# Projections by channel quarters with kept partial sums, row-sum modulation and split waits for the weights' parts

### Which function is being tuned?

```python
def layer(x, cond, ...):                      # D_MODEL 2048, D_FF 5632, 8 + 8 heads, all float32
    sh1, sc1, g1, sh2, sc2, g2 = split(silu(cond) @ w_mod + b_mod, 6)
    z = (x * (1 + sc1) + sh1) @ w_in          # columns: na q, k, v (1024 each), q_lat 512, kv_lat 512, k_rope 64
    q = rmsnorm(q_lat) @ w_q_b                # 8 heads x (128 nope + 64 rope)
    c_kv = rmsnorm(kv_lat); k_nope, v_m = split(c_kv @ w_kv_b)
    o_na  = neighbourhood_attention(na_q, na_k, na_v, cached k, v, bias table)
    o_mla = attend([q_nope, rope(q_rope)], [k_nope, rope(k_rope)], v_m)   # latent keys and cached context
    x = layernorm(ALPHA * x + g1 * (concat(o_na, o_mla) @ w_o))
    h = x * (1 + sc2) + sh2
    gate, up = split(h @ w_gu)
    return layernorm(ALPHA * x + g2 * ((silu(gate) * up) @ w_down))
# outputs: y for both kinds of token, and the context tokens' na k, na v, c_kv, k_rope
```

### What does the change do?

- The projections of `w_in` all run by channel quarters. For quarter g the chunks `k`, `q`, `v` (both halves), `kv` and `ql` of that quarter are used together, in two sets that share the PSUM banks. At each change of set the partial sums are copied out by ScalarE or added to the kept ones by VectorE. After each quarter of the first three, 8 modulation chunks have been spread between its 8 weight chunks.
- The modulation chunks are laid out by output column on the partitions, and SiLU(cond) is spread over all partitions, so that VectorE makes one instruction of 2048 columns a chunk with a row sum; TensorE's folds are gone, and the three modulation chunks that TensorE took go to VectorE too.
- The last four modulation chunks are streamed around the first norm. The chunk of `kr` is half as long, and its 16 products with a separate low part become part of the other 32.
- TensorE waits for a half's high part, makes the two products with it, and waits for the low part only before the third.
- The probabilities are scaled by ScalarE and turned by a transpose, where TensorE multiplied them with a diagonal that VectorE made. The mask of the second attention is in the keys' 65th row, no product of its own. Its output alternates between two banks.
- The rows of gains and gates are made from three-part columns, turned and copied by TensorE with a selection matrix, where VectorE made diagonals.
- Additions of the bias, `x1` and the last quarter of the output go from GpSimd to VectorE.
- In HBM the rows of the weight chunks lie 8704 bytes apart, not 8192.

```diff
+LATE_MODS = 4
+ROW_PITCH = 2048 + 128
...
+SETS = (("k", 0), ("k", 1), ("q", 1), ("v", 1)), (("kv", 0), ("v", 0), ("ql", 0), ("q", 0))
+SEGMENTS = ((0, 0), (1, 2), (3, 3)), ((0, 1), (2, 3))
+MODS_AFTER = (2, 1, 0, 0, 2, 2, 0, 1), (3, 2, 0, 0, 1, 1, 0, 1), (2, 1, 0, 0, 2, 2, 0, 1)
+SAVED_WITH = {"k": "main", "kv": "main", "v": "v", "q": "q", "ql": "l"}
+
+
+def quad_chunks(g):
+    first = 0 if g in (0, 2) else 1
+    todo = [("w", name, half, g) for which in (first, 1 - first) for name, half in SETS[which]]
+    if g == 3:
+        todo.insert(6, ("w", "kr", 0, 0))
+    return todo
+
+
+def set_of(name, half):
+    return 0 if (name, half) in SETS[0] else 1
+
+
+def segment_of(name, half, g):
+    return [n for n, (a, b) in enumerate(SEGMENTS[set_of(name, half)]) if a <= g <= b][0]
+
+
+def nth_save(name, half, g):
+    return (1, 3, 5)[segment_of(name, half, g)] if set_of(name, half) == 0 else (2, 4)[segment_of(name, half, g)]
+
+
+def evictions(g, todo, n):
+
+    order = [(g, s) for s in todo]
+    if g and n < 2:
+        order = [(g - 1, s) for s in quad_chunks(g - 1)[-2:]] + order
+        n += 2
+    if n < 2:
+        return []
+    q, s = order[n - 2]
+    name, half = s[1:3]
+    if name == "kr" or q != SEGMENTS[set_of(name, half)][segment_of(name, half, q)][1]:
+        return []
+    if name == "k" and half == 0:
+        return []
+    return [("save", SAVED_WITH[name], 1 + segment_of(name, half, q) if name == "ql" else nth_save(name, half, q))]
...
+    S += [("modcol", 0), ("h", 0, 0)]
+    for g in range(3):
+        todo = quad_chunks(g)
+        for n, (s, mods_after) in enumerate(zip(todo, MODS_AFTER[g])):
+            S.append(s)
+            if n == 0:
+                S.append(("h", g, 1))
+            S.extend(evictions(g, todo, n))
+            take(mods_after)
+        S += [("modcol", g + 1), ("h", g + 1, 0)]
+
+    todo = quad_chunks(3)
+    rest = []
+    extra = {("q", 0): [("kvnorm", 0)], ("k", 0): [("kvnorm", 1)], ("k", 1): [("kvnorm", 2)], ("kr", 0): [("caches",)],
+             ("q", 1): [("kr_swap",)], ("v", 1): [("qlnorm",), ("kr_rope",)]}
+    S += [todo[0], ("h", 3, 1)]
+    for n, s in enumerate(todo):
+        rest += [s] if n else []
+        rest += evictions(3, todo, n) + extra.get(s[1:3], [])
+    rest += [("turn_ckv",), ("save", "q", 5), ("turn_ql",), ("ql_evac",), ("save", "v", 5), ("ckv_evac",),
+             ("turn_q", 0), ("qT_evac", 0), ("turn_q", 1), ("qT_evac", 1)]
...
+    S += [("turn_h",), ("w", "gu", 0, 0), ("wo_evac", 3)]
+    take(1)
+    S += [("ln1",), ("h2", 0), ("h2", 1), ("w", "gu", 0, 1)]
+    take(1)
+    S += [("h2", 2), ("h2", 3)]
+    take(1)
+    S += [("w", "gu", 0, 2)]
+    take(1)
+    S += [("modcol", NGROUPS - 1)]
...
-            def gemv(s):
+            def row_sum(s):
 
                 g, i = s[1:]
-                n, m = AT[s], 4 * SUMS[s]
+                n, w = AT[s], raw[:, AT[s] % SLOTS, :]
                 dve.wait_ge(loaded[n % SLOTS], 16 * (n // SLOTS + 1))
-                if i == 0 and g >= 2:
-
-                    dve.wait_ge(folded, g - 1)
-                for x in range(4):
-                    cols = slice(x % 2 * 512, (x % 2 + 1) * 512)
-                    w, a, c = raw[:, n % SLOTS, x * 512:(x + 1) * 512], acc[:, g % 2, cols], conds[:, 2 * i + x // 2:2 * i + x // 2 + 1]
-                    if i == 0 and x < 2:
-                        ins = W.tensor_scalar(a, w, c, None, ALU.mult)
-                    else:
-
-                        dve.wait_ge(mod_acc, m + x - 1)
-                        ins = W.scalar_tensor_tensor(out=a, in0=w, scalar=c, in1=a, op0=ALU.mult, op1=ALU.add)
-                    ins.then_inc(mod_acc, 1)
+                W.scalar_tensor_tensor(out=w, in0=w, scalar=1.0, in1=condb[:, :], op0=ALU.mult, op1=ALU.mult,
+                                       accum_out=msum[:, 8 * g + i:8 * g + i + 1]).then_inc(mod_summed, 1)
...
-                own.link(W.reciprocal(rs[:, m % 2, 1:2], rs[:, m % 2, 0:1]))
-                W.tensor_scalar(diag2[:, m % 2, :], idt[:, :], rs[:, m % 2, 1:2], None, ALU.mult).then_inc(diag_ready, 1)
+                    dve.wait_ge(prob_ready, m - 1)
+                W.reciprocal(rs[:, m % 2, 1:2], rs[:, m % 2, 0:1]).then_inc(inv_ready, 1)
...
+                elif s[0] == "soft":
+                    m = s[1]
+                    act.wait_ge(inv_ready, m + 1)
+                    A(probs(m), probs(m), ACT.Copy, scale=rs[:, m % 2, 1:2]).then_inc(prob_ready, 1)
...
+                elif s[0] == "save":
+                    which, n = s[1:]
+                    if which == "main" and n == 1:
+                        for b in (0, 2):
+                            act.wait_ge(w_used, used_after("k", b // 2, 0))
+                            A(kpart[:, 2 * b:2 * b + 4, :].rearrange("p h c -> p (h c)"), bank_pair(b), ACT.Copy).then_inc(main_saved, 1)
...
+                    if which == "main" and n == 3:
+                        for b in (0, 2):
+                            dve.wait_ge(w_used, used_after("k", b // 2, 2))
+                            part = kpart[:, 2 * b:2 * b + 4, :].rearrange("p h c -> p (h c)")
+                            W.tensor_tensor(part, bank_pair(b), part, ALU.add).then_inc(main_saved, 1)
...
+                elif s[0] == "bias":
+                    h, b = s[1], s[1] % 2
+                    dve.wait_ge(rpb_in[b], 16 * (h // 2 + 1))
+                    if h < 2:
+                        dve.wait_ge(krc_in, 48)
+                        W.tensor_copy(bias[:, b, 2 * P:], mna[:, 2 * P:])
+                    else:
+
+                        dve.wait_ge(bias_used, h - 1)
+                    for k0, c0, w in ((0, WC // 2, OWN_COLS), (P, 0, WC // 2), (P + P // 2, WIN_COLS - WC // 2, WC // 2)):
+                        keys = slice(k0, k0 + ROWS * w)
+                        table = rpbr[:, b, c0:c0 + ROWS * NRPB].rearrange("p (r c) -> p r c", c=NRPB)[:, :, 0:w]
+                        ins = W.tensor_tensor(bias[:, b, keys].rearrange("p (r c) -> p r c", c=w), table,
+                                              mna[:, keys].rearrange("p (r c) -> p r c", c=w), ALU.add)
+                    ins.then_inc(bias_ready, 1)
...
+                elif s[0] == "x1":
+                    c = s[1]
+                    cols = slice(c * 512, (c + 1) * 512)
+                    dve.wait_ge(xn_ready, 4)
+                    dve.wait_ge(row_ready, 6)
+                    own.link(W.tensor_tensor(x1[:, cols], xs[:, cols], ROW_G[:, cols], ALU.mult))
+                    W.tensor_tensor(x1[:, cols], x1[:, cols], ROW_B[:, cols], ALU.add).then_inc(x1_ready, 1)
...
-                    pe.wait_ge(lo_ready, m + 1)
+                    pe.wait_ge(lo_ready if name == "kr" else hi_ready, m + 1)
...
+                                mm(ps[bank + t][:, :], token_tile(t, 0, kb + kk), hi[:, w], start=first and kk == 0, stop=False)
+                                mm(ps[bank + t][:, :], token_tile(t, 1, kb + kk), hi[:, w], start=False, stop=False)
+                        pe.wait_ge(lo_ready, m + 1)
+                        for t in range(tiles):
+                            for kk in range(2):
+                                w = slice(kk * 512, (kk + 1) * 512)
+                                ins = mm(ps[bank + t][:, :], token_tile(t, 0, kb + kk), lo[:, w], start=False, stop=last and kk == 1)
...
+                            mm(out, xh[:, kb + kk, :], hi[:, w], start=first and kk == 0, stop=False)
+                            mm(out, low, hi[:, w], start=False, stop=False)
+                        pe.wait_ge(lo_ready, m + 1)
+                        for kk in range(2):
+                            w = slice(kk * 512, (kk + 1) * 512)
+                            ins = mm(out, xh[:, kb + kk, :], lo[:, w], start=False, stop=last and kk == 1)
...
-                        ins = mm(pt_psum(m)[:, k * P:(k + 1) * P], probs(m)[:, k * P:(k + 1) * P], diag2[:, m % 2, :],
-                                 start=True, stop=True)
+                        ins = turn(pt_psum(m)[:, k * P:(k + 1) * P], probs(m)[:, k * P:(k + 1) * P], idt[:, :])
...
-                    g = s[1]
-                    pe.wait_ge(mod_acc, 4 * (SUMS["mod", g, 7] + 1))
-                    if g >= 1:
-                        pe.wait_ge(modcol_ready, g)
-                    if g == 4:
-
-                        pe.wait_ge(kr_ready, 1)
-
-                    begun = ("mod", g, 6) in PE_MODS
-                    for j in range(8):
-                        ins = mm(ps[6][:, j:j + 1], acc[:, g % 2, j * P:(j + 1) * P], ones[:, 0:1],
-                                 start=not begun, stop=j == 7 or not begun)
-                    ins.then_inc(folded, 1)
...
-                    for x in range(2):
-                        ins = mm(ps[row_banks(r, half) + x][:, :], ones[:, :], (diag if r else diag0)[:, n % 2, x * 512:(x + 1) * 512], start=True, stop=True)
+                    for k in range(8):
```

(96 more changed lines are left out.)

452 lines of the change are left out of this document (245 added, 207 removed).

### What does the profiler show before the change?

One profiled execution on the slowest core, in us unless ns is written; L12 is line 12 of the kernel. 1 busy time (PEld: TensorE's weight loads), 2 busy tenths in 40 slices (PEclk: granted clock), 3 DMA queues, 4 the chain that ended last, 5 costly groups with the idle time before them and its releaser, 6 DMA issues.

```text
span 1005.7 us, 10323 instructions; the slowest of 8 cores (994.9 to 1005.7 us)
## 1 busy us (share of the span) xinstructions
PE 852.3 (85%) x3902; PEld 676.1 (67%) x3902; DVE 791.2 (79%) x969; ACT 491.4 (49%) x589; POOL 41.4 (4%) x64
## 2 busy tenths in 40 slices
PE   0197697799989788898889799998999999999994
PEld 0176576697877678855567577776777777776773
DVE  3777777778776788869669888889888888887886
ACT  0223223523344433222156767675777776666663
POOL 1000000040000110000000000004000000000001
PEclk9996897899998899989779999999999999999998
DMA  8999999999997998878689979997999999999992
GB/s 273 345 332 305 345 338 312 329 308 328 335 324 273 313 333 298 266 274 273 208 272 319 307 245 341 341 334 255 321 337 341 340 329 339 339 337 333 335 335 106
DMA packets 44482, 309.68 MB, mean 308 GB/s; under 512 B 5648, under 2 KB 5776, under 8 KB 7440
## 3 DMA queue, kind: packets, MB, share of 16 engines
q1 hardware_dynamic: 41616, 298.87, 88.8%
q0 software_dynamic: 2240, 10.00, 3.1%
q10 hardware_dynamic: 576, 0.15, 0.1%
HBM read 306.61 MB, written 2.39 MB: 307 GB/s over the span
## 4 chain that ended last, share of the span: by engine, by line
DMA 43%; DVE 24%; PE 22%; ACT 8%; issue 3%; SPq 0%; DVEq 0%
DMA raw<-in_wstream 43%; DVE wlo L704 11%; DVE acc L723 8%; ACT whi L530 5%; PE banks L930 5%; PE banks L932 5%; PE banks L931 5%; PE banks L1114 1%; PE banks L1090 1%; PE banks L1089 1%; PE banks L1149 1%; PE banks L1203 1%; ACT xg L567 1%; ACT hx L570 1%; DVE mx L742 0%
## 5 line engine op out<-in xcount | busy, mean ns | idle before, releaser
L530 ACT ACTIVATE whi<-raw 128x1024 fp32r<-128x1024 f32 x370 | 377.6, 1056 | 354.7 <-DMA raw<-in_wstream 317.7
L704 DVE TENSOR_TENSOR wlo<-raw,whi 128x1024 fp32r<-128x1024 f32 x370 | 445.9, 1244 | 108.3 <-ACT whi L530 104.4
L723 DVE SCALAR_TENSOR_TENSOR acc<-raw,conds,acc 128x512 f32<-128x512 f32 x348 | 237.8, 748 | 28.7 <-DMA raw<-in_wstream 28.6
L930 PE MATMUL banks<-whi,h2h 128*128 128x512 f32 x352 | 146.0, 415 | 8.7 <-DVE wlo L704 7.2
L932 PE MATMUL banks<-whi,h2l 128*128 128x512 f32 x352 | 140.4, 399 | 0.0
L931 PE MATMUL banks<-wlo,h2h 128*128 128x512 f32 x352 | 139.9, 397 | 0.0
L930 PE MATMUL banks<-whi,hx 128*128 128x512 f32 x176 | 75.5, 429 | 31.0 <-DVE hx L815 20.1
L930 PEld LDWEIGHTS banks<-whi,h2h 128*128 128x128 f32 x352 | 66.7, 190 | 30.6 <-DVE wlo L704 11.9
L930 PE MATMUL banks<-whi,fh 128*128 128x512 f32 x176 | 71.8, 408 | 8.5 <-DVE wlo L704 8.2
L931 PEld LDWEIGHTS banks<-wlo,h2h 128*128 128x128 f32 x352 | 66.9, 190 | 17.4 <-issue 2.4
L932 PEld LDWEIGHTS banks<-whi,h2l 128*128 128x128 f32 x352 | 66.7, 190 | 16.2
(11 more groups left out here) (188 smaller groups left out, 1051.3 us busy)
## 6 DMA issues: line engine op xcount, KB each, us to landing
raw<-in_wstream SPq DMA_DIRECT2D x284, 1024.0 KB, 8.8
xg<-in_xkeys POOLq DMA_DIRECT2D x4, 1024.0 KB, 13.0
rpbr<-in_rpb POOLq DMA_DIRECT2D x8, 144.0 KB, 7.2
xs<-in_xown POOLq DMA_DIRECT2D x1, 1024.0 KB, 11.0
out_y<-xs SPq DMA_DIRECT2D x4, 256.0 KB, 2.2
ropek<-in_rope_keys POOLq DMA_DIRECT2D x1, 512.0 KB, 12.7
V<-in_vc POOLq DMA_DIRECT2D x1, 512.0 KB, 18.2
KTt<-in_kcT POOLq DMA_DIRECT2D x1, 512.0 KB, 9.7
```

The costliest lines, as they stand in the source:

```text
L530: A(whi[:, m % HALVES, :], raw[:, n % SLOTS, x * 1024:(x + 1) * 1024], ACT.Copy).then_inc(hi_ready, 1)
L704: W.tensor_tensor(wlo[:, m % HALVES, :], raw[:, n % SLOTS, x * 1024:(x + 1) * 1024], whi[:, m % HALVES, :].bitcast(f32), ALU.subtract).the ...
L723: ins = W.scalar_tensor_tensor(out=a, in0=w, scalar=c, in1=a, op0=ALU.mult, op1=ALU.add)
L930: mm(out, ah, bh, start=first, stop=False)
```

### What were the times without the change?

| | |
|---|---|
| time of three runs | 1003.92, 1038.80, 1055.26 us (median 1038.8) |
| profiled execution, its own time | 1007.52 us |
| its span, slowest of 8 cores (range) | 1005.7 us (994.9 to 1005.7) |
| TensorE busy | 852.3 us (85%) |
| VectorE busy | 791.2 us (79%) |
| ScalarE busy | 491.4 us (49%) |
| GpSimd busy | 41.4 us (4%) |
| moved by DMA | 309.68 MB, mean 308 GB/s |
| stream of weights | 284 issues of 1024.0 KB, 8.8 us from issue to landing |
| chain that ended last | DMA 43%, VectorE 24%, TensorE 22%, ScalarE 8% |

### Did it help?

The edit saved 4.4% of the run time.

The changed kernel takes 960.74 us (median; 959.98 to 965.20), against 1003.92 and 1007.89 us for the kernel before: a ratio of 0.956, 95% interval 0.950 to 0.962. The profiled execution took 965.20 us, its span is 963.4 us on the slowest core.

A forecast was written before the change was run, and what follows sets the result against it. The prediction took the weight stream as the bound, waiting in places for VectorE; gains of 10, 12, 18, 10, 4 and 1.5 us, 55 us in all, led from 1007.5 to 952 us, 8 times in 10 between 922 and 988.

The forecast's parts named there:

- The stream bounds the kernel and rests where the steps stand densest, and there the gain lies: Weight stream waits for buffers between 320 and 600 us; 12 us off 320 to 440, 18 us off 440 to 520.
- VectorE gets 65 us lighter, and this is what frees the stream: Modulation: 2.25 us a chunk instead of 2.99, on 93 chunks; 65 us less VectorE work after TensorE's three chunks.
- TensorE loses its folds: Modulation: TensorE loses the folds, on which the chain stood several times; no size given.
- 10 us off the first 320 us: Start of the kernel, up to 320 us: 10 us won, at about 335 GB/s where the work allows.
- 10 us off 520 to 600 us, with modulation chunks around the norm: Stretch from 520 to 600 us: 10 us won with modulation chunks streamed around the norm.
- Early high parts give little late in the kernel: Last 400 us: early high parts give little, as the stream already runs near its rate there.
- 4 us later in the kernel: After 600 us: 4 us won, besides 1.5 us for the half chunk.
- The other side: ScalarE in the probabilities' chain, and the pitch: Bank hand-overs with ScalarE stall TensorE, or the 8704-byte pitch costs 35 us atop a halved gain: 1015 us; slower 0.06.

The follow-up runs named there:

- two close relatives of it: The changed kernel with TensorE waiting for the low part first, and the changed kernel with the attention's old scaling and one output bank: ratio 0.959 each.
- VectorE's old price: The kernel before with row sums, no folds, and a 512-column multiplication by 1.0 on VectorE before each row sum: ratio 0.977 (0.973 to 0.981), 986.2 us.

### Why was the prediction right in its sum and wrong in its cause?

The forecast was 952 us, faster, with a range of 922 to 988; 960.7 us was measured, a ratio of 0.956. The sum came near partly by luck, as terms that were too large and terms that were too small or lacking offset each other. The main cause of the gain is the modulation by row sums: put alone into the kernel before, they give a ratio of 0.974 (0.971 to 0.978) on one chip and 0.976 (0.972 to 0.980) on another, over half of the 4.4%. And in them it is first the folds that they do away with, TensorE's eight one-column products a group and VectorE's wait for them: with the short row sums and the folds kept, the ratio is 0.989 (0.984 to 0.994), on one chip with the 0.976.

- **The stream bounds the kernel and rests where the steps stand densest, and there the gain lies.** Right. The attention went from 4.01 to 3.33 us a chunk, 337 to 343 GB/s where 249 and 231 had been. By the moments at which the chunks were issued, 16 us were won between 320 and 440 us of the kernel before and 20 us between 440 and 520 us, where 12 and 18 us had been forecast.
- **VectorE gets 65 us lighter, and this is what frees the stream.** This step failed, in its size and in its cause. The new instruction was priced well (2.29 us and 0.08 us for its readout, against an estimated 2.25), the old one was not: the mean of 748 ns counts steps that overlap, and four of them take 2.73 to 2.80 us, not 2.99. The modulation kept VectorE busy 248.4 us before and 226.4 us after, 22 us less. And VectorE's time was not what held the stream: with row sums, no folds and a further instruction of 0.42 us in front of each row sum, VectorE was busy 803.5 us on the slowest core, more than the 791.2 us before the change, and the kernel still took 0.977 (0.973 to 0.981), 0.001 above row sums alone; the intervals leave about half a per cent for it. The prediction took the engine that the DMA's queue named, VectorE, for the engine that bounds. VectorE is only the last in the row: it works in order, was busy 27.8 of the 40 us from 480 to 520 us, and stood behind TensorE.
- **TensorE loses its folds.** Said in half a sentence and given no price; it was the largest term of those measured one by one. In the stage from the first attention to the output projection there were five folds, 80 recorded products, 11.0 us busy with 2.9 us of waiting for VectorE on one core, on an engine that was busy 142.4 of the stage's 167.5 us. With folds put back beside the row sums the stage is 9.5 us longer on core 7, which had the same mean granted clock with and without them (156.3 against 146.8 us), with 9.5 us more of TensorE's busy time and none of VectorE's. The medians of the cores are further apart (161.7 against 145.9 us), in part because two cores of the kernel with folds had a lower clock. The whole kernel is about 13 us longer (1.3 points). Up to the attention the six folds there cost nothing that can be seen: it is reached at 336.1 us with them and at 335.5 us without.
- **10 us off the first 320 us.** Wrong: the chunk issued at 320 us before was issued 7 us later. Up to the attention a chunk takes 3.65 us where it took 3.61. The changed kernel reaches the attention 22 us sooner only because 7 chunks, 26 us at that pace, were moved behind. The quarters with kept partial sums thus bought no speed where they stand. What the moving itself is worth was not separated.
- **10 us off 520 to 600 us, with modulation chunks around the norm.** Too large: 3 us were won in that stretch. With all modulation chunks ahead of the output projection the ratio is 0.961 (0.957 to 0.964), against 0.956 for the changed kernel and 0.959 for two close relatives of it on the same chip: 2 to 5 us, not clear of the noise.
- **Early high parts give little late in the kernel.** Borne out: with TensorE waiting for the low part first the ratio is 0.959 (0.955 to 0.964).
- **4 us later in the kernel.** Too small, and by another way: 10 us were won after 600 us, about half of them by x1, the first norm's output with its gain and bias. The gated projection takes 275.6 us with x1 on VectorE and 280.5 us with x1 on GpSimd, in two kernels on one chip with the same chunks there. The mechanism, GpSimd stopping VectorE, was not in the prediction, which counted x1 as a cost of the change.
- **The other side: ScalarE in the probabilities' chain, and the pitch.** Neither came. With the old scaling and one output bank the ratio is 0.959 (0.956 to 0.962). With rows 8192 bytes apart (and four other parts undone) the down projection took 135.0 us, against 136.2.

What stays open: 1.8 points lie between row sums alone (0.974) and the whole change (0.956). Some 5 us are x1, 2 to 5 us the modulation chunks at the norm, and 5 us show up ahead of `wo`, between two kernels of one chip with the same 136 chunks there (488.8 us with row sums alone, 483.4 us with the quarters, the mask in the keys and the new attention); these parts were not told apart. Within the row sums, 1.1 points are left between the kernel with folds (0.989) and the kernel before, though VectorE's old price alone gives back only 0.1; that the two hurt more together than one by one is likely and not shown. How the folds' 13 us divide between their products and the waits on either side was not tried.

### What carries over to other kernels?

A wait that names an engine names the last in a chain of engines that each work in order. Before its time is priced, look at how busy it is in just that stretch, and how busy the others are: here the named engine was busy 27.8 of 40 us, and another's work counted. The sure way is to give one engine its old work back and leave the other relieved. A small hand-over (TensorE for eight columns, then back to VectorE) costs its full time in the stage where its engine is the limit, and can cost nothing elsewhere. The mean duration of instructions that overlap is not what one of them adds; busy time over count is nearer. An elementwise instruction given to GpSimd to relieve VectorE can stop VectorE for most of its length.

### What did the runs show of the hardware?

- GpSimd's additions and multiplications of two SBUF tensors hold VectorE's. One subtraction of 1024 columns, 1.22 us otherwise, lasted 5.55 us beside them, and three took 11.49 us beside 10.25 us of GpSimd; with x1 put back on GpSimd in the changed kernel the longest was 5.56 us. The Trainium skill, "SBUF — State Buffer", section "SBUF: two separate sides", says that the pair of ports the two share is an exclusive lock for the whole instruction, also for a VectorE instruction with two SBUF inputs against a GpSimd one that reads SBUF; the rows agree.
- The attention's length went with TensorE's granted clock where TensorE was the limit. With row sums alone the eight cores of one execution took 137.9 us at a mean granted clock of 0.99 to 156.5 us at 0.83. In the changed kernel, which the stream bounds there, 148.4 us at 0.86 and 150.7 us at 0.77 are hardly apart.
- The granted clock fell beside folds and without them. In the kernel before it fell during the fold at 438.49 us: the stretch from 440 to 450 us has 0.51, which is the level of 1.2 GHz, and the same pair of products takes 1.44 us instead of 0.81. But row sums alone, without folds, had a dip of their own (0.53 at 430 to 440 us), and core 7 had 0.90 over the whole attention with folds and 0.90 without. So the folds were not shown to lower it. The Trainium skill, "TensorE: Matmul & The Clock Gate", section "What's actually happening", has the clock set by how busy the engine has been; no run here tells what in the attention makes it fall.
- A row sum over 2048 columns costs VectorE 2.29 us and a second instruction of 0.08 us, 1.12 ns a column for the first. Steps of 512 columns lasted 748 ns each but overlapped; by their busy time, 237.8 us for 348, a step is 683 ns, or 1.33 ns a column.
